# Low halves of the first projection's weights made on VectorE, and an earlier load of the second spare expert

**Trace summary.** How to read it: one execution, slowest core, us unless ns; L and a number is a source line. 1 busy time by engine, 2 the same in 40 slices (tenths; PEclk the granted TensorE clock), 3 DMA queues, 4 the chain that set the end, 5 groups by cost and what they waited for, 6 DMA issues and landing times.

```text
span 667.9 us, 9160 instructions
## 1 busy us (share of the span) xinstructions
PE 552.3 (83%) x3247; PEld 364.8 (55%) x3247; DVE 337.1 (50%) x784; ACT 174.1 (26%) x327; POOL 181.1 (27%) x220
## 2 busy tenths in 40 slices
PE   1748999999999967999997899887798999988800
PEld 1337874466675644666886465544465666654500
DVE  2195536458999568865447234322233343333327
ACT  4150224322206576543474000000000000000113
POOL 1062524023326000940010463222222323331100
PEclk9868999999999989899997999999999999999965
DMA  8991120337693604403289499999999999999354
GB/s 361 384 344 45 50 78 0 126 127 285 237 359 127 252 1 177 158 13 89 88 330 415 144 225 346 375 386 386 379 401 403 407 406 383 396 392 406 161 220 165
DMA packets 41044, 167.48 MB, mean 251 GB/s; under 512 B 12132, under 2 KB 12164, under 8 KB 25904
## 3 DMA queue, kind: packets, MB, share of 16 engines
q1 hardware_dynamic: 34880, 156.42, 62.8%
q0 software_dynamic: 5984, 10.57, 4.8%
q10 hardware_dynamic: 144, 0.00, 0.0%
HBM read 162.69 MB, written 12.67 MB: 263 GB/s over the span
## 4 chain that ended last, share of the span: by engine, by line
PE 61%; DMA 23%; DVE 8%; issue 3%; ACT 3%; POOL 2%; SPq 1%; POOLq 0%; DVEq 0%; ACTq 0%
DMA region_w<-in_w_up_dram 18%; PE ps L1194 11%; PE ps L1112 7%; PE ps L953 6%; PE ps L916 5%; PE ps L1213 5%; PE ps L906 4%; PE ps L910 4%; DMA region_w<-in_w_ada_dram 4%; PE ps L889 3%; PE ps L841 3%; PE ps L1178 2%; POOL split_w L455 2%; PE ps L1140 1%; PE ps L1036 1%
## 5 line engine op out<-in xcount | busy, mean ns | idle before, releaser
L1194 PE MATMUL ps<-region_w,region_y 128*64 128x256 f32 x736 | 85.9, 386 | 14.8 <-DMA region_w<-in_w_up_dram 13.1
L1194 PEld LDWEIGHTS ps<-region_w,region_y 128*64 128x64 f32 x736 | 61.1, 139 | 46.1 <-issue 24.3
L458 POOL TENSOR_TENSOR split_w<-region_w,split_w 128x512 fp32r<-128x512 f32 x40 | 52.2, 1337 | 111.7 <-ACT split_w L445 111.7
L1553 ACT ACTIVATE region_y<-ps 64x256 f32<-64x256 f32 x32 | 12.1, 378 | 252.7 <-PE ps L1194 252.7
L2073 DVE TENSOR_TENSOR region_y<-region_y,ps 64x256 f32<-64x256 f32 x32 | 13.5, 423 | 124.3 <-ACT region_y L1553 124.3
L778 POOL DMA_INDIRECT y_dram<-region_y,small x32 | 32.3, 1008 | 150.7 <-DVE region_y L2094 148.9
L1213 PE MATMUL ps<-region_w 128*64 128x512 f32 x176 | 42.6, 601 | 9.5 <-issue 9.0
L916 PE MATMUL ps<-split_w 128*128 128x512 f32 x128 | 36.9, 417 | 5.3 <-POOL split_w L455 5.3
L906 PE MATMUL ps<-split_w 128*128 128x512 f32 x128 | 35.3, 420 | 5.5 <-ACT split_w L1297 5.5
L766 POOL DMA_INDIRECT region_t<-h_dram,small x32 | 31.5, 983 | 28.1 <-POOL small L763 28.1
L1178 PEld LDWEIGHTS ps<-ident,region_t 64*128 64x128 f32 x256 | 30.6, 200 | 12.7 <-issue 12.7
(11 more groups left out here) (274 smaller groups left out, 948.2 us busy)
## 6 DMA issues: line engine op xcount, KB each, us to landing
region_w<-in_w_gate_dram SPq DMA_DIRECT2D x23, 1024.0 KB, 20.8
region_w<-in_w_up_dram SPq DMA_DIRECT2D x23, 1024.0 KB, 28.0
region_w<-in_w_down_dram SPq DMA_DIRECT2D x22, 1024.0 KB, 27.6
region_w<-in_w_ada_dram SPq DMA_DIRECT2D x16, 1024.0 KB, 5.9
region_w<-in_w_ada_dram SPq DMA_DIRECT2D x4, 2048.0 KB, 17.8
region_w<-in_w_in_dram SPq DMA_DIRECT2D x4, 2048.0 KB, 12.4
region_v<-in_w_down_dram SPq DMA_DIRECT2D x8, 1024.0 KB, 24.3
region_qk<-in_w_gate_dram SPq DMA_DIRECT2D x7, 1024.0 KB, 17.4
```

What stands on the lines that cost most here:

```text
L458: eng.tensor_tensor(lo[:, row, :], raw(w)[:, row, :], hi[:, row, :], ALU.subtract).then_inc(pchain, 1)
L1194: last = pe.matmul(ps[2 + j % 2][CAP * m:CAP * m + CAP, 0:FE], xgT[:, j % 2, k, :], (w_g, w_u)[m][:, k * FE:(k + 1) * FE], start=(k == 0), ...
```

**Old kernel.**

| what | value |
|---|---|
| time, median of 3 runs | 670.96 us (667.61 to 675.88) |
| profiled execution, time | 669.67 us |
| profiled execution, span | 667.9 us |
| mean granted TensorE clock | 0.946 |
| busy: TensorE matmul / VectorE / ScalarE / GpSimd | 552.3 / 337.1 / 174.1 / 181.1 us |
| moved by DMA | 167.48 MB, mean 251 GB/s |
| chain that ended last, shares | PE 61%, DMA 23%, DVE 8%, issue 3%, ACT 3%, POOL 2% |
| experts' weights in that chain (region_w from w_up) | 18% |
| low halves by GpSimd in that chain (L455) | 2% |

**Reference program.**

```python
mod = silu(c) @ w_ada + b_ada                      # shift1, scale1, gate1, shift2, scale2, gate2
h = rms_norm(x, g_pre_mix) * (1 + scale1) + shift1
q, k, v, qi, ki, wi, xr, xg = split(h @ w_in)      # qi comes first in the kernel
y_attn = sparse_indexed_attention(rope(q), rope(k), v, rope(qi), rope(ki), wi)
y_rnn = rglru_branch(xr, ...) * gelu(xg)
x = x + gate1 * rms_norm(concat(y_attn, y_rnn) @ w_out, g_post_mix)
h2 = rms_norm(x, g_pre_ffn) * (1 + scale2) + shift2
# top-1 of 4 groups, then top-2 of its 8 experts; each expert: (silu(h2 @ gate) * (h2 @ up)) @ down
x = x + gate2 * rms_norm(hierarchical_moe(h2, ...), g_post_ffn)
```

**Change tried.** VectorE makes all eight low pieces of the first weights and the low half of the small indexer weights; GpSimd begins with the second weights. The scaling of h and its halves go by three parts of the tokens (128, 128, 256) and not by two (128, 384), and the order on VectorE and ScalarE is new. At the router the two dummy matmuls ahead of the last tile's positions are gone, and five instead of seven follow the table. The load of expert 17 waits for the transposes of the last rows and for their store, no longer for the router's logits and the first gather.

```diff
--- before.py
+++ after.py
@@ -397,7 +397,7 @@
         NADA = 2 * KD
 
 
-        W_HI, W_LO, WO_PIECES = sum(PIECES), sum(PIECES) - PIECES[0] // 2 + 1, 4
+        W_HI, W_LO, WO_PIECES = sum(PIECES), sum(PIECES[1:]), 4
 
         ADA_TURNS = ((0,), (1,), (2, 3), (4,), (5, 6), (7,), (8, 9), (10,), (11,), (12,), (13, 14), (15,))
 
@@ -445,6 +445,7 @@
             act.activation(halves(w)[0][:, k, :], raw(w)[:, k, :], ACT.Copy).then_inc(hi_ready, 1)
 
         pool_rows = [3]
+        PARTS = (slice(0, P), slice(P, 2 * P), slice(2 * P, S))
 
         def split_lo(eng, w, i, done):
 
@@ -463,8 +464,9 @@
         def wait_lo(pe, w):
 
             if w == QI:
-                pe.wait_ge(lo_odd, KD // 2)
-            pe.wait_ge(lo_ready, KD // 2 + (1 + 2 * w if w > QI else 0))
+                pe.wait_ge(lo_odd, KD)
+            else:
+                pe.wait_ge(lo_ready, 2 * w)
 
         def wait_used(eng, w):
 
@@ -650,9 +652,8 @@
             load_expert(sp, SPARE, spare_w[0], spare_loaded)
             sp.wait_ge(x2_ready, NT)
             sp.dma_start(gate_row, mod_vector(GATE2).partition_broadcast(P)).then_inc(rows_loaded, 16)
-            sp.wait_ge(logit_mm, NT)
+            sp.wait_ge(h2T_done, 2 * NT)
             sp.wait_ge(h2_stored, 16 * NT)
-            sp.wait_ge(gathered[0], 16)
             load_expert(sp, SPARE + 1, spare_w[1], spare_loaded)
 
             def reload(used, e, j):
@@ -722,14 +723,9 @@
             pool.wait_ge(pchain, 3)
             pool.dma_start(table_dram.rearrange("(p n) one -> p (n one)", p=P), clear).then_inc(table_clear, 16)
 
-            for w in range(6):
+            for w in range(1, 6):
                 for i in range(PIECES[w]):
-                    if w == QI and i % 2 == 1:
-                        continue
                     split_lo(pool, w, i, lo_ready)
-                if w == QI:
-                    pool.wait_ge(kiwi_hi_ready, 1)
-                    pool.tensor_tensor(kiwi_both[:, :, 1, :], w_kiwi, kiwi_both[:, :, 0, :], ALU.subtract).then_inc(lo_ready, 1)
             for c in range(RC):
                 pool.wait_ge(hi_ready, W_HI + WO_PIECES + (c if c < RC - 1 else RC))
                 pool.tensor_tensor(mix_lo[:, 4 + c, :], mixT[:, 4 + c, :], mix_hi[:, 4 + c, :], ALU.subtract).then_inc(pchain, 1)
@@ -898,13 +894,13 @@
                     pe.wait_ge(v_out, u - 1 - NROPE)
                 w_hi, w_lo = halves(w)
                 rows = slice(t * P, (t + 1) * P)
-                if u < 2:
+                if u < 3:
                     pe.wait_ge(h_hi_ready, u + 1)
                 for k in range(KD):
                     if t == 0 and (w == QI or k == 0):
                         pe.wait_ge(hi_ready, piece(w, k)[1] if w == QI else piece(w, PIECES[w] - 1)[1])
                     pe.matmul(ps[u % 2][:], h_hi[:, k, rows], w_hi[:, k, :], start=(k == 0), stop=False)
-                if u < 2:
+                if u < 3:
                     pe.wait_ge(h_lo_ready, u + 1)
                 for k in range(KD):
                     pe.matmul(ps[u % 2][:], h_lo[:, k, rows], w_hi[:, k, :], start=False, stop=False)
@@ -923,7 +919,7 @@
                     pe.transpose(ps[7][:, 0:32], par_rows, ident[0:32, 0:32]).then_inc(par_T, 1)
                 if w == QI:
                     pe.wait_ge(kiwi_hi_ready, 1)
-                    pe.wait_ge(lo_ready, KD // 2 + 1)
+                    pe.wait_ge(lo_odd, KD + 1)
                     if t >= 2:
                         pe.wait_ge(ki_ready, t - 1)
                     out = ps[4 + 2 * (t % 2)]
@@ -1160,14 +1156,13 @@
             positions(range(EARLY), 1)
             router(3)
             to_table(range(EARLY), 1)
-            keep_busy(1, 2)
             positions((EARLY,), 2)
             to_table((EARLY,), 2)
 
             for t in range(NT):
                 last = pe.matmul(ps[5][:, 0:NE], ones_b[:], chosen[:, t, :], start=(t == 0), stop=(t == NT - 1))
             last.then_inc(pos_mm, 1)
-            keep_busy(1, 7)
+            keep_busy(1, 5)
 
             def rows_T(e, j, turn):
                 pe.wait_ge(gathered[j], turn * 16 + 16)
@@ -1293,14 +1288,18 @@
 
             for i in range(3):
                 split_hi(act, QI, i)
-            act.wait_ge(h_ready, KD)
-            act.activation(h_hi[:, :, 0:P], hT[:, :, 0:P], ACT.Copy).then_inc(h_hi_ready, 1)
+
+            def h_high(m):
+                act.wait_ge(h_ready, KD * (m + 1))
+                act.activation(h_hi[:, :, PARTS[m]], hT[:, :, PARTS[m]], ACT.Copy).then_inc(h_hi_ready, 1)
+
+            h_high(0)
             for i in range(3, KD):
                 split_hi(act, QI, i)
-            act.wait_ge(h_ready, 2 * KD)
-            act.activation(h_hi[:, :, P:S], hT[:, :, P:S], ACT.Copy).then_inc(h_hi_ready, 1)
             act.wait_ge(kiwi_loaded, 16)
             act.activation(kiwi_both[:, :, 0, :], w_kiwi, ACT.Copy).then_inc(kiwi_hi_ready, 1)
+            h_high(1)
+            h_high(2)
             act.wait_ge(par_sb, 2)
             act.activation(spt[:, 0:RC], spt[:, 0:RC], ACT.Exp, scale=-1.0).then_inc(sp_exp, 1)
 
@@ -1638,18 +1637,28 @@
             dve.wait_ge(xT_even, KD // 2)
             dve.wait_ge(xT_odd, KD // 2)
 
-            parts = (slice(0, P), slice(P, S))
-            for part in parts:
+            def make_h(m):
                 for k in range(KD):
-                    dve.tensor_scalar(hT[:, k, part], hT[:, k, part], mod1[:, KD + k:KD + k + 1], mod1[:, k:k + 1],
+                    dve.tensor_scalar(hT[:, k, PARTS[m]], hT[:, k, PARTS[m]], mod1[:, KD + k:KD + k + 1], mod1[:, k:k + 1],
                                       ALU.mult, ALU.add).then_inc(h_ready, 1)
-            for m, part in enumerate(parts):
+
+            def h_low(m):
                 dve.wait_ge(h_hi_ready, m + 1)
                 dve.wait_ge(h_ready, KD * (m + 1))
-                dve.tensor_tensor(h_lo[:, :, part], hT[:, :, part], h_hi[:, :, part], ALU.subtract).then_inc(h_lo_ready, 1)
-                if m == 0:
-                    for i in range(1, KD, 2):
-                        split_lo(dve, QI, i, lo_odd)
+                dve.tensor_tensor(h_lo[:, :, PARTS[m]], hT[:, :, PARTS[m]], h_hi[:, :, PARTS[m]], ALU.subtract).then_inc(h_lo_ready, 1)
+
+            make_h(0)
+            for i in range(3):
+                split_lo(dve, QI, i, lo_odd)
+            h_low(0)
+            for i in range(3, KD):
+                split_lo(dve, QI, i, lo_odd)
+            dve.wait_ge(kiwi_hi_ready, 1)
+            dve.tensor_tensor(kiwi_both[:, :, 1, :], w_kiwi, kiwi_both[:, :, 0, :], ALU.subtract).then_inc(lo_odd, 1)
+            make_h(1)
+            make_h(2)
+            h_low(1)
+            h_low(2)
 
             def rope(u):
 
```

**Forecast.** The prediction took TensorE to lead the waits at front and router, and full transfers to bound the experts. Its terms, 6 + 3 + 4 - 2 = 11 us from 670.96 us, gave 660 us, range 653 to 667 us.

**Outcome.** Faster: a run takes 0.85% less time than it did.

The changed kernel takes 664.49 us (median of 20 runs, 660.62 to 667.56) against 671.16 us (median of 20, 666.04 to 678.63). The ratio is 0.9915, 95% interval 0.9894 to 0.9936: faster by 0.85%, or 5.7 us of 671.16, about half of the 11 us that were forecast. Some executions of the kernel before fall into a slower state, about 1% longer; the ratio leaves them out, and so it is not the quotient of the two medians (0.9901).

The account below looks back on a forecast made before the run.

Parts of the forecast that it names:

- I count 6 us: First projection's front: TensorE's 5.35 us wait for w_in's low halves goes, VectorE's first scalings 0 to 2 us shorter; 6 us.
- nothing is taken back there: Front: VectorE's remaining work lasts until about 54 us, but TensorE does not ask for it before the second and third tile.
- About 3 us shorter: Router: without the 3.76 us filler ahead of the last tile's positions, the chain to the first gather shortens about 3 us.
- About 4 us of queue disappear: Experts: issuing the second spare expert's 3.1 MB (7.8 us) earlier removes about 4 us of queue by the first reload.
- I take off 2 us: Router to experts: the gap moves partly behind the load and first gathers share queues with it; 2 us lost.
- The forecast's worst case: Load holds first gathers 7.8 us, experts start at half clock another 4 us, front partly kept: 677 us; over 2% slower: 0.03.
- The sum of 11 us: Whole kernel: 6 (front) + 3 (router) + 4 (load) - 2 (gathers) = 11 us off 670.96 us.

**Why the time fell into the range and the sum was wrong.**

The main cause of the measured 0.85% is that the moved load and the shorter filler together clear the DMA before the experts' first reload. The load puts 3.1 MB of the second spare expert into an empty stretch. GpSimd issues the slot table's eight small stores 4.5 us earlier, 2.8 us of that by the shorter filler, while the first reload comes 1.6 us later; so all eight now lie ahead of that reload, where before five came behind it, beside full weight transfers. From the first reload to the last wait for weights it then takes 227.4 us in place of 236.2 us. Neither part does it alone: with the load alone this stretch is 232.0 us and the kernel's ratio 1.0012 (0.9971 to 1.0054); with filler and front but without the load 233.7 us and 0.9995 (0.9959 to 1.0031). Load and filler together, on the old front, give 226.9 us and 0.9927 (0.9888 to 0.9965). That the stores are the missing piece was measured by leaving them out: with the load alone the stretch falls from 232.0 to 227.5 us and the ratio to 0.9851 (0.9797 to 0.9904), with the whole change it stays (227.4 and 227.1 us).

- **"I count 6 us" for the front, from TensorE's wait for low halves: this step failed.** The wait of 5.35 us did go, and the first tile ended 9.0 us earlier. But the forecast that "nothing is taken back there" was wrong. ScalarE and, behind it, GpSimd take up the next weights 9.0 us earlier too, and GpSimd at 59.68 us then works beside VectorE's chain of 128x4 steps, four of which take 1.2 us in place of 0.17 us; the second tile's rope comes late and TensorE waits 3.7 us at the fourth tile. 3.4 us are left in the two traces, and with the front alone the kernel measured 1.0007 (0.9982 to 1.0033). The second fault is in the reading of the trace before: GpSimd's 10.06 us for two pieces was one outcome, not a price. In two of four traces of the old front they took 2.63 us, where they started ahead of VectorE's subtractions. The Trainium skill's page "SBUF — State Buffer", section "SBUF: two separate sides", says of the port pair that VectorE and GpSimd share: when a GpSimd step meets a VectorE step that needs the pair (one in a two-port mode, or one with two SBUF inputs while GpSimd reads SBUF), whichever starts first keeps it for its whole instruction and the other waits. The trace agrees: 0.17 us steps become 1.2 us, about one GpSimd subtraction (5.01 us for four), and in the old front it was GpSimd's pieces that grew when VectorE subtracted beside them.

- **"About 3 us shorter" to the first gather: the size held, and what it was worth did not.** The filler gave 2.8 us there, and with 1.7 us from ahead of it the gather was issued 4.5 us earlier. The first reload nonetheless came 1.6 us later. The gain came through the table's stores, which stand behind the gathers on GpSimd and which the prediction did not have.

- **"About 4 us of queue disappear" by the earlier load: a term was missing.** The load alone took 4.2 us off the stretch against the trace of the kernel before, but only 1.8 us against that of the front alone, and did not make the kernel measurably faster. The whole stretch lost 8.8 us, because the stores went out of it as well; where they stay in it, they cost 4.5 us (232.0 against 227.5 us).

- **"I take off 2 us" for gathers beside the load: mis-sized.** The first gather took 7.46 us in place of 3.6. TensorE, out of filler, waited 2.66 us for it, and the first expert's matmuls took 6.59 us in place of 3.67 at a granted clock of 0.50, the 1.2 GHz level. From the gather's issue to the first reload it took 17.1 us in place of 11.0: 6.1 us lost, which ate the 4.5 us. The size is not fixed: in the trace of the changed kernel without the stores this way took 13.3 us, with those matmuls at 3.67 us. The forecast's worst case had named just this pair; it came true in part, and the shorter queue behind it outweighed it.

The sum of 11 us added parts that do not add: one of them needs another, and what comes earlier ahead of the gather is lost at it. That the 664.49 us still lie within the stated range, 4.5 us above the 660 us, is in part luck: the 6 us of the front came to nothing that the kernel's time shows, the loss at the gather was three times the 2 us taken off, and the stores, which were not counted, made up for much of it.

What stays open: each stretch is read from one trace, and such traces differ by more than their kernels do. With the load in its old place the stretch is 236.2 us before and 233.8 us with the front alone, with five stores behind the first reload in both, and the spans are 667.9 and 663.1 us although the ratio is 1.0007. Against the second of them the whole change takes 6.4 us off the stretch and not 8.8. By this difference single microseconds of a stretch are good to some 2 us, an estimate, and the gain itself rests on the ratios. Open is also whether the stores would still clear the first reload if TensorE kept its clock and that reload came sooner.

**What to carry to other kernels.**

This kernel's experts, bound by transfers, ended at their first request plus everything that still stood in the queue then, small stores included; in such a stage count what is issued around the first request, not only the bytes that a change moves. A wait that vanishes in front of one engine lets others start earlier: look up what they do next, and whom they then work beside. And where two engines contend, a long duration in one trace is one outcome of a race, not a price.

**What the runs showed of the hardware.**

The eight small stores, of 128 single four-byte elements each, together took 4.5 us from a stream of weight transfers when four of them were issued behind its first request (232.0 against 227.5 us without them, one trace each), and no more than 0.3 us when all were issued into a gap (227.4 against 227.1 us). In the five microseconds in which they overlapped (385 to 390 us), 67 GB/s moved in place of 359. The Trainium skill's page "DMA: Bandwidth & Descriptors", section "Specifications", asks for at least 512 B in a transfer for full rate and says that smaller ones are read, modified and written; the direction agrees, while the mechanism is not seen in these traces.

A VectorE step on 128x4 elements took 0.17 us alone and 1.2 us beside GpSimd's 128x512 subtractions. Holding GpSimd until those steps were done moved the same lengthening to the next steps (a 128x8 step took 1.25 us), and TensorE's wait became 4.42 us in place of 3.7.
